# Down projections' last chunk: product 4 accumulated on product 7's PSUM banks, and GpSimd adding the sum of products 1 and 6 alone

### What is the reference?

```python
# block 1 (inner width 2816)
x = x + (silu(h @ w_gate) * (h @ w_up)) @ w_down
x = rms_norm(x, final_norm)
# block 2 (inner width 4096)
f = square(relu(h @ w_ff1)) @ w_ff2
x = x + rms_norm_2(f, g_post_ffn)
```

### What was edited?

It acts on the last chunk of each down projection only. Product 4's matmuls go on in the four banks of product 7, so that the bank holds the sum of the two, and one addition by VectorE brings both to quarter 21. Before its first matmul in such a bank TensorE waits until VectorE has added product 7 from there to quarter 22 (`bk.empty(key)`). The last two items of product 7 are taken block by block, so that banks 0 and 1 are full earlier than 2 and 3. VectorE adds the banks of blocks 0 and 1 in its loop, at i = 6, behind the steps of i = 5 and ahead of the split of item 6 and of `fin(0, 6)`; those of blocks 2 and 3 follow the loop. GpSimd adds DV (products 1 and 6) to quarter 22 right after quarter 12, and to quarter 21 there too in block 2, behind the norm's steps in block 1. The number of matmuls and of additions stays the same.

```diff
@@ -87,6 +87,14 @@
         self.next = b + 1
         self.held[b] = hold
         assert self.place.get(key, (b, self.uses[b])) == (b, self.uses[b]), key
+        self.place[key] = b, self.uses[b]
+        self.order.setdefault(key, len(self.order))
+        self.uses[b] += 1
+        return b
+
+    def again(self, key, before):
+        b = self.place[before][0]
+        assert self.held[b] and self.place.get(key, (b, self.uses[b])) == (b, self.uses[b]), key
         self.place[key] = b, self.uses[b]
         self.order.setdefault(key, len(self.order))
         self.uses[b] += 1
@@ -617,7 +625,7 @@
         k = len(CHUNKS[lay]) - 1
         if tt < 4:
             return [bk.out(("pd", lay, k, "P3", tt))]
-        return [bk.out(("pd", lay, k, "P4", tt - 4)), c.at("d_v", (lay, k, "22", tt - 4))]
+        return [bk.out(("pd", lay, k, "P4", tt - 4)), bk.out(("pd", lay, k, "P7", tt - 4))]
 
     def parts(lay, m):
         return [(c0, wd) for mm, c0, wd in BLOCKS[lay] if mm == m]
@@ -921,23 +929,34 @@
 
                 def part(i, b):
                     key, op = d_key(lay, n, b), DOP[lay, n, i]
-                    if i == 0:
-                        open_bank(key)
+                    if i == 0 and n == last - 1:
+                        bk.again(key, d_key(lay, n - 1, b))
+                        w.wait_ge(*bk.empty(key))
+                    elif i == 0:
+                        open_bank(key, n == last - 2)
                     w.wait_ge(*c.at("d_al", (lay, n, i)))
                     w.wait_ge(*lo_done(op))
                     hh, hl = d_slot(lay, n, i, 0)[:, blk(b)], d_slot(lay, n, i, 1)[:, blk(b)]
                     wh, wl, dst = half_slot(WH, op), half_slot(WL, op), PS[:, bk.at(key), :]
-                    e.matmul(dst, hl, wh, start=(i == 0), stop=False)
-                    e.matmul(dst, hh, wl, start=False, stop=False)
-                    mm = e.matmul(dst, hh, wh, start=False, stop=(i == g - 1))
+                    e.matmul(dst, hl, wh, start=(i == 0 and n < last - 1), stop=False,
+                             skip_group_check=(n == last - 1))
+                    e.matmul(dst, hh, wl, start=False, stop=False, skip_group_check=(n == last - 1))
+                    mm = e.matmul(dst, hh, wh, start=False, stop=(i == g - 1), skip_group_check=(n == last - 1))
                     if i == g - 1:
                         mm.then_inc(*bk.fill(key))
                     elif b == 3 and n < last - 1:
                         mm.then_inc(*c.inc("d_mm", (lay, n, i)))
 
-                if n < last - 1:
+                if n < last - 2:
                     for i in range(g):
                         for b in range(4):
+                            part(i, b)
+                elif n == last - 2:
+                    for i in range(g - 2):
+                        for b in range(4):
+                            part(i, b)
+                    for b in range(4):
+                        for i in range(g - 2, g):
                             part(i, b)
                 else:
                     for bs in ((0, 1), (2,), (3,)):
@@ -947,6 +966,8 @@
                         if lay == 1 and bs[0] < 3:
                             back(3, bs[0])
                             back(3, bs[0] + 1)
+                    for b in range(4):
+                        bk.drop(d_key(lay, n, b))
                 for i in range(g):
                     used(DOP[lay, n, i], d_key(lay, n, 3))
             LAST[ops[DOP[lay, last - 1, g - 1]][2] + 1] = d_key(lay, last - 1, 3)
@@ -2053,6 +2074,9 @@
                     w.wait_ge(*bk.out(("pd", lay, k, "P1", b)))
                     w.wait_ge(*place_written(k, b))
                     e.tensor_tensor(DV[:, b, :], ps, DV[:, b, :], ALU.add).then_inc(*bk.free(key))
+                elif p == "P7" and n == last - 2:
+                    w.wait_ge(*c.at("d_v", (lay, k, "22", b)))
+                    e.tensor_tensor(d_out("22", b), ps, d_out("22", b), ALU.add).then_inc(*bk.free(key))
                 elif p == "P7":
                     w.wait_ge(*bk.out(("pd", lay, k, "P6", b)))
                     w.wait_ge(*c.at("d_v", (lay, k, "12", b)))
@@ -2079,13 +2103,16 @@
                         d_sum(lay, n + 2, i)
                     if i < 4 and n and STEPS[lay][n - 1][1] != "P1":
                         add(n - 1, i)
+                    if n == last - 2 and i == 6:
+                        add(n, 0)
+                        add(n, 1)
                     if i < len(CHUNKS[lay][STEPS[lay][n + 1][0]]):
                         d_split(lay, n + 1, [i])
                     if n == last - 2:
                         fin(0, i)
                 if n == last - 2:
                     feed(d_key(lay, n - 1, 3))
-            for b in range(4):
+            for b in range(2, 4):
                 add(last - 2, b)
             for b in range(4):
                 if lay == 1 and b % 2 == 0:
@@ -2594,24 +2621,24 @@
                     add_v("11", "P1", b)
                 for b in range(4):
                     add_v("12", "P6", b)
-                if k == len(CHUNKS[lay]) - 1:
-                    for s in range(N_ROWS):
-                        fin(0, s)
-                    feed(d_key(lay, last - 3, 3))
                 if k < len(CHUNKS[lay]) - 1:
                     for b in range(4):
                         add_v("21", "P7", b)
                         add_v("22", "P7", b)
-                elif lay == 1:
-                    for q in ("21", "22"):
-                        for b in range(4):
-                            add_v(q, "P7", b)
+                    continue
+                for b in range(4):
+                    add_v("22", "P6", b)
+                if lay == 2:
+                    for b in range(4):
+                        add_v("21", "P6", b)
+                for s in range(N_ROWS):
+                    fin(0, s)
+                feed(d_key(lay, last - 3, 3))
+                if lay == 1:
+                    for b in range(4):
+                        add_v("21", "P6", b)
                 else:
-                    for b in range(4):
-                        add_v("21", "P7", b)
-                        add_v("22", "P7", b)
-                        if b == 1:
-                            fin(1, 0)
+                    fin(1, 0)
             feed(d_key(lay, last - 2, 3))
             feed(d_key(lay, last - 1, 3))
 
...
```

More of the change, by code:

```diff
@@ L3059, in fin1 @@
             if tt == 0:
-                w.wait_ge(*c.at("d_v", (1, len(CHUNKS[1]) - 1, "22", 3)))
+                w.wait_ge(*c.at("d_v", (1, len(CHUNKS[1]) - 1, "21", 3)))
                 e.dma_start(LNG[:, :], bcast(a["sgu_ln_g_2"], 512)).then_inc(*c.inc("ln", "g", 16))
```

### What did one profiled run look like?

One profiled execution on the slowest core, in us unless ns is written; L12 is line 12 of the kernel. 1 busy time (PEld: TensorE's weight loads), 2 busy tenths in 40 slices (PEclk: granted clock), 3 DMA queues, 4 the chain that ended last, 5 costly groups with the idle time before them and its releaser, 6 DMA issues. The chain is left out here.

```text
span 2554.1 us, 34986 instructions
## 1 busy us (share of the span) xinstructions
PE 2522.4 (99%) x12846; PEld 2104.3 (82%) x12846; DVE 1548.2 (61%) x2565; ACT 1033.6 (40%) x2091; POOL 1208.6 (47%) x971
## 2 busy tenths in 40 slices
PE   8999999999999999999999999999999999999998
PEld 7888888777888888888888878899889888888886
DVE  6555444675536545454698752257556666587787
ACT  5332333584214332332444552157645233254443
POOL 4587766354525766666221762214556444200204
PEclk9999999999999999999999999999999999999999
DMA  6565665705551233332752345547443333364434
GB/s 219 202 239 206 230 224 190 278 18 201 187 181 74 98 126 124 115 109 106 280 194 98 111 144 171 168 96 167 140 130 110 110 114 116 143 221 155 166 107 157
DMA packets 171158, 397.55 MB, mean 156 GB/s; under 512 B 22818, under 2 KB 43938, under 8 KB 167330
## 3 DMA queue, kind: packets, MB, share of 16 engines
q1 hardware_dynamic: 170988, 395.32, 45.4%
HBM read 282.69 MB, written 112.31 MB: 155 GB/s over the span
## 5 line engine op out<-in xcount | busy, mean ns | idle before, releaser
L2398 POOL TENSOR_TENSOR WL<-WRAW,WH 128x512 fp32r<-128x512 f32 (+1 forms) x150 | 249.6, 1665 | 360.6 <-ACT WH L1103 360.3
L866 PE MATMUL PS<-HH,WL 128*128 128x512 f32 (+1 forms) x976 | 367.2, 376 | 1.0 <-DVE HS L1992 1.0
L869 PE MATMUL PS<-HH,WH 128*128 128x512 f32 (+1 forms) x976 | 366.1, 375 | 0.0
L868 PE MATMUL PS<-HL,WH 128*128 128x512 f32 (+1 forms) x976 | 366.1, 375 | 0.0
L1628 DVE TENSOR_TENSOR WL<-TS,WH 128x512 fp32r<-128x512 f32 x228 | 230.9, 1018 | 173.1 <-ACT WH L1103 173.0
L930 PE MATMUL PS<-WH,DAL 128*128 128x512 f32 x756 | 294.4, 389 | 0.0
L932 PE MATMUL PS<-WH,DAH 128*128 128x512 f32 x756 | 294.1, 389 | 0.0
L931 PE MATMUL PS<-WL,DAH 128*128 128x512 f32 x756 | 294.1, 389 | 0.0
L2590 POOL TENSOR_TENSOR X<-X,DV 128x512 f32<-128x512 f32 x56 | 90.1, 1632 | 353.0 <-DVE DV L2055 270.2
L866 PEld LDWEIGHTS PS<-HH,WL 128*128 128x128 f32 x976 | 183.7, 188 | 34.2 <-DVE HS L1992 1.3
L869 PEld LDWEIGHTS PS<-HH,WH 128*128 128x128 f32 x976 | 183.7, 188 | 33.2
(11 more groups left out here) (354 smaller groups left out, 5881.4 us busy)
## 6 DMA issues: line engine op xcount, KB each, us to landing
WRAW<-in_u_f SPq DMA_DIRECT2D x56, 512.0 KB, 3.7
WRAW<-in_u_in SPq DMA_DIRECT2D x54, 512.0 KB, 3.8
WRAW<-scr_t SPq DMA_DIRECT2D x52, 512.0 KB, 3.6
scr_h<-HS SPq DMA_DIRECT2D x96, 256.0 KB, 2.1
WRAW<-in_u_gu SPq DMA_DIRECT2D x44, 512.0 KB, 3.3
scr_t<-TTa SPq DMA_DIRECT2D x19, 1024.0 KB, 4.8
WRAW<-in_u_out SPq DMA_DIRECT2D x24, 512.0 KB, 3.5
scr_x<-X SPq DMA_DIRECT2D x24, 512.0 KB, 4.9
```

Of the source, the lines that this page charges most:

```text
L866: e.matmul(PS[:, b, 0:wd], wl[:, blk(kk)], op_moving(q, kk, c0, wd, 0), start=(kk == 0), stop=False)
L868: e.matmul(PS[:, b, 0:wd], wh[:, blk(kk)], op_moving(q, kk, c0, wd, 1), start=False, stop=False)
L869: mm = e.matmul(PS[:, b, 0:wd], wh[:, blk(kk)], op_moving(q, kk, c0, wd, 0), start=False, stop=(kk == 3))
L2398: e.tensor_tensor(lo, raw, hi.bitcast(F32), ALU.subtract).then_inc(*c.inc("w_lo_p", i))
```

### What were the times without the change?

| | us |
|---|---|
| median of three runs | 2557.12 |
| lowest to highest | 2556.09 to 2557.84 |
| span of the profiled execution | 2554.1 |
| TensorE busy | 2522.4 (99%) |
| VectorE busy | 1548.2 (61%) |
| ScalarE busy | 1033.6 (40%) |
| GpSimd busy | 1208.6 (47%) |

### What happened to the run time?

The kernel now needs 0.69% more time.

The changed kernel took 2574.45 us (median of four runs; 2573.18 to 2576.06) against 2557.47 us for the kernel before in the same comparison (four runs, 2556.09 to 2557.84): 17.0 us more, a ratio of 1.0069 (95% interval 1.0056 to 1.0081). It is slower, as forecast, and the time lies 0.45 us above the range of 2562 to 2574.

What follows compares the result with a forecast made beforehand. TensorE was taken to bound the kernel up to its last matmul, then a VectorE, GpSimd and ScalarE chain. Block 1's 9.4 us and block 2's 3.0 made 12.4 on 2557.1: 2569.5, predicted as 2569 us, range 2562 to 2574.

Steps and rivals of the forecast that it cites:

- Where the wait ends: At product 4's first matmul, TensorE waits for VectorE's addition at i = 6: stalls of 7.2 us (block 1) and 4.8 (block 2).
- GpSimd's part: Before the norm steps, GpSimd's eight additions hold VectorE up: 0 to 1.5 us more in block 1, 0 to 4 in block 2.
- the sum: Over both blocks: 7.2 + 1.5 + 0.7 in block 1, 4.8 + 1.5 + 2 - 5.3 = 3.0 in block 2, together 12.4 us.
- The clock: After each of TensorE's two stalls, a lowered granted clock may slow matmuls: 1.5 us more for each.
- The slack at the end: Behind block 2's last matmul, the last addition no longer waits behind GpSimd's additions: 5.3 us come back.
- The strongest way to no slowdown: At product 7's banks, VectorE comes before TensorE needs them; both stalls vanish, end some 5 us earlier, 2552; faster: chance 0.05.

### Why the direction was right and the size was too small

**The main cause.** Product 4 accumulates in product 7's banks, so its first matmul waits until VectorE has added product 7 from the first of them to quarter 22, and VectorE's program comes to that 8 to 10 us after product 7 is done. TensorE, which before went from product 7 to product 4 without a gap, stood still for 9.8 us in the first block and 8.3 us in the second: 18.1 us, for a kernel that got 17.0 us slower. With the two additions moved from i = 6 to i = 4 of VectorE's loop, and nothing else, the waits were 4.9 and 1.3 us, and the kernel took 2.7 us more than the one before instead of 17.0. With product 4 in its own banks, in the changed order of VectorE and GpSimd, it took 3.7 us more. The first of these shows that the addition's place in the loop sets most of the loss, the second that most of it goes through the shared banks. Both times are net: in each kernel 4.8 to 4.9 us come back behind the last matmul, as in the changed one. With its own banks product 4 still waited 3.0 us in the first block, the transposes 1.7 us there, and product 4 again 2.0 us in the second, since VectorE was late; that part belongs to the order of VectorE and GpSimd, not to the sharing.

**Where the wait ends: right.** The forecast placed the additions from the timeline of before: between two norm steps in the first block, at the split of item 6 in the second. That gave waits of 7.2 and 4.8 us without GpSimd's part. The kernel without GpSimd's additions of DV measured 7.1 and 4.6 us.

**GpSimd's part: the step that failed.** The forecast had it as an estimate, 0 to 1.5 us in the first block and 0 to 4 us in the second, with 0.7 and 2 in the sum. Against the kernel without these additions the waits were 2.7 us (9.8 against 7.1) and 3.7 us (8.3 against 4.6) longer: 6.4 us where the sum had 2.7, and in the first block beyond the range given. Without GpSimd's moved additions the kernel took 10.6 us more than the one before, with them 17.0, which agrees, to the 1 us or so between the two comparisons. The forecast gave this term as a bare estimate, without working it out from durations. While the additions follow each other, each split of VectorE that reads two SBUF operands takes 1.78 us instead of 0.68, and each of GpSimd's additions 1.70 (nine in 15.29 us) instead of 1.30: the two take turns. Eight moved additions in the second block and four in the first hold VectorE up for longer than its waits there (1.43 us per item in the second block) can absorb, and it carries the rest to i = 6. A VectorE addition out of PSUM, with one SBUF operand, kept 0.68 us under such additions of GpSimd (at 1420.38, within GpSimd's five of 1414.83 to 1423.31). The price could be read before the change, from the kernel before, where GpSimd adds to quarter 12:

```profile
2485.90 1.78 POOL L2590 TENSOR_TENSOR X<-X,DV 128x512 f32<-128x512 f32 x1 [1.83 <-DVE DV L2055]
...
2486.44 1.78 DVE L1935 TENSOR_TENSOR WL<-WRAW,WH 128x512 fp32r<-128x512 f32 x1
...
2493.99 0.69 DVE L1932 TENSOR_TENSOR DAL<-HLF,DAH 128x512 fp32r<-128x512 f32 x1 [1.43 <-ACT DAH L1326]
```

As an estimate from these rows: eight splits longer by 1.10 us are 8.8 us; VectorE's waits in the stretch that follows are three of 1.43 and one of 0.83 (ahead of the split at 2502.15), 5.1 together; 3.7 us are left over, and 3.7 were measured in the second block. That it fits so closely is in part chance, as the steps behind that stretch shifted too. The Trainium skill, page "SBUF — State Buffer", section "Who interferes with whom", states that a VectorE instruction with two SBUF inputs contends with a GpSimd instruction that reads SBUF, and that one with at most one SBUF input, outside the modes that use both ports, does not. The trace agrees: 1.78 us for the first kind, 0.68 us for the second.

**The clock: right in kind, a little low.** The sum had 1.5 us for each wait. Measured, by the time the same matmuls took, 2.0 us in the first block (thirty in 8.8 us, before 6.8) and 1.7 in the second (product 4 in 23.2 us, before 21.5). The granted clock fell to 0.50 during the wait; the matmuls were back at 0.39 us each 4.0 us after the first one in the first block and 3.4 us in the second. Until then one began every 0.43 us in place of 0.23. The Trainium skill, page "TensorE: Matmul & The Clock Gate", section "What's actually happening", says that the slow state is the default and activity releases it; the trace agrees, with 0.50 at the first matmuls after the wait.

**The slack at the end: right, 4.8 us for 5.3.** Before, the last addition had begun 5.3 us after its bank was full, behind GpSimd's additions. With these gone it begins 0.7 us after the start of the last matmul, and 4.8 us of the 10.1 us that the second block lost come back. The remainder of the chain at the end (gain, root, last norm step) is untouched: 6.7 us from the start of the last addition to the end of the span, before and after.

**A wait that went.** In the first block the transposes of the norm had waited 0.7 us for a bank in the kernel before; they no longer do. The sum left it out.

The ledger: first block 9.8 + 2.0 - 0.7 = 11.1 us by its parts, 10.7 by the shift of the timelines; second block 8.3 + 1.7 - 4.8 = 5.2, and 5.3 by the shift. Together the parts are 16.3 us, where the forecast had 9.4 + 3.0 = 12.4. Of the 3.9 us between them, 3.7 are GpSimd's part, 0.7 the clock and 0.5 the smaller slack, less 0.7 for the vanished wait and 0.3 for the two waits without GpSimd. The measured 17.0 us are another 0.7 us above the parts, and that stays open. The profiled execution has 1.3 us more that arose before the changed code, in two waits of TensorE. They are no part of the change as far as shown: the profiles of the three other kernels with the same first chunk lack them.

**The strongest way to no slowdown,** that VectorE would reach product 7's banks before TensorE needs them, did not come true: even without GpSimd's moved additions it came 7.1 and 4.6 us late, and these additions moved to where they hold it up.

### What carries over to other kernels?

Accumulating a second product in a bank that another engine must read in between makes the matmul wait until that engine's program comes to the read: find the reading instruction in the engine's timeline, take its end, and compare it with the end of the first product. Put that read as early in the program as its bank is full, ahead of work that has time: two loop steps earlier took the waits here from 18.1 to 6.2 us. Look also at what the change frees at the end, since a net figure hides it. When additions are moved from the end of a stage to an engine that shares SBUF reads with the busy one, count them at the full length of a turn for both (here 1.70 us), as rows of before already show it.

### What did the runs show of the hardware that was not expected?

- With both queues full, VectorE's splits (two SBUF operands) and GpSimd's additions (SBUF to SBUF) kept one pace, one instruction of each in turn: the splits, 0.68 us alone, came every 1.70 us (2504.73, 2506.43, 2508.13), and GpSimd's 1.30 us additions took 1.70 us each.
- A wait of 2.0 us was followed by the lower clock. With product 4 in its own banks a wait of 2.0 us, in front of which TensorE had been busy, stood before matmuls of 0.63 us at a granted clock of 0.50; behind a wait of 1.3 us, with the additions at i = 4, the clock stayed at 1.00. What makes the difference was not tried.
